# Value projection moved to the front on unscaled x, and small loads moved to other queues, in a hybrid decoder layer

### Which function is being tuned?

```python
def _rmsnorm(x, w):
    xf = x.astype(jnp.float32)
    y = xf * lax.rsqrt(jnp.mean(xf * xf, axis=-1, keepdims=True) + RMS_EPS)
    return (y * w.astype(jnp.float32)).astype(x.dtype)
...
    (a_q, a_k, a_v, a_f, s_z, s_xbc, s_dt, m_q, m_k, m_v, m_i, m_f, m_o, g_raw) = [
        h @ w for w in jnp.split(w_in, SPLIT_POINTS, axis=-1)]
    y_att = _forgetting_attention(a_q, a_k, a_v, a_f + att_f_bias)
    y_ssd = _ssd_mixer(s_z, s_xbc, s_dt, ssd_conv_w, ssd_conv_b, ssd_dt_bias, ssd_a_log, ssd_d, ssd_norm_w)
    y_ml = _mlstm_mixer(m_q, m_k, m_v, m_i, m_f, m_o, ml_conv_w, ml_conv_b, ml_i_bias, ml_f_bias, ml_norm_w)
...
    for layer in range(DEPTH):
        h = _rmsnorm(x, norm1_w[layer])
        x = x + _hybrid_mixer(h, w_in[layer], ...)
        h = _rmsnorm(x, norm2_w[layer])
        x = x + _hier_moe(h, ...)
    return _rmsnorm(x, final_norm_w)
```

### What does the change do?

Values are projected first, from x that is transposed and weighed but not divided by its root mean square; the row factor is applied when ScalarE copies the product out of its bank. TensorE then spreads the row factors over the partitions, and VectorE makes the scaled h from the weighed x behind units 3 and 5. The first half of block 0 is loaded by a transfer of its own. The small loads of parameters and biases move from the queues of ScalarE and SyncE to GpSimd's, behind the landing of that half, three narrow weight loads to ScalarE's, and the skip weights come as one row that GpSimd spreads out. The identity has a semaphore of its own.

```diff
-    qkv, xbc = blocks_of("aq") + blocks_of("ak") + blocks_of("av"), blocks_of("xbc")
-    order = [b for pair in zip(qkv, xbc) for b in pair] + qkv[len(xbc):] + blocks_of("z") + blocks_of("mo")
+    qk, xbc = blocks_of("aq") + blocks_of("ak"), blocks_of("xbc")
+    order = blocks_of("av") + [b for pair in zip(qk, xbc) for b in pair] + blocks_of("z") + blocks_of("mo")
...
-    follow[3].append(("small", 0))
-    follow[6].append(("sums", 0))
-    follow[10].append(("rows", 0))
+    follow[1].append(("scales", 0))
+    follow[4].append(("params", 0))
+    for t in range(2):
+        follow[3 + 2 * t].append(("scaled", t))
+    follow[9].append(("small", 0))
+    follow[12].append(("sums", 0))
+    follow[16].append(("rows", 0))
...
-                sp.dma_start(ring_at(n), weights_of(*source).rearrange("(c p) n -> p c n", p=P))\
-                    .then_inc(w_in_sem[n % RING], 16)
-                if n == RING - 1:
-                    for at in (0, 32):
-                        sp.dma_start(bias_raw[at:at + 6, :], gate_bias[0].rearrange("(r n) -> r n", r=6)).then_inc(bias_in, 16)
-
-                    col = 0
-                    for name, width, bias in (("af", 16, att_f_bias), ("dt", 16, ssd_dt_bias), ("mi", 4, ml_i_bias),
-                                          ("mf", 4, ml_f_bias)):
-                        sp.dma_start(wsm[:, :, col:col + width],
-                                      lay[:, COL[name]:COL[name] + width].rearrange("(c p) n -> p c n", p=P)).then_inc(gate_in, 16)
-                        sp.dma_start(bsm[:, col:col + width], bias[0:1, :].to_broadcast([P, width])).then_inc(gate_in, 16)
-                        col += width
-                    sp.dma_start(alog[:, :], ssd_a_log[0:1, :].to_broadcast([P, 16])).then_inc(gate_in, 16)
-                    for i in range(2):
-                        with nc.allow_non_contiguous_dma("eight values"):
-                            sp.dma_start(dsk[64 * i:64 * i + 64, :],
-                                          ssd_d[0:1, :].rearrange("a (c two) -> a c two", two=2)[:, :, i]
-                                          .to_broadcast([64, KC])).then_inc(gate_in, 16)
+                to, w = ring_at(n), weights_of(*source).rearrange("(c p) n -> p c n", p=P)
+                if n == 0:
+                    sp.dma_start(to[:, 0:2, :], w[:, 0:2, :]).then_inc(first_in, 16)
+                    to, w = to[:, 2:4, :], w[:, 2:4, :]
+                sp.dma_start(to, w).then_inc(w_in_sem[n % RING], 16)
...
             pool.memset(ident[:, :], 0.0).then_inc(consts, 1)
+            pool.wait_ge(consts, 1)
+            aff(ident[:, :], [[-1, P]], ALU.not_equal, 0, 1, 1.0).then_inc(ident_ready, 1)
+            pool.memset(eps[:, :], EPS).then_inc(consts, 1)
...
+            pool.wait_ge(first_in, 16)
+            rows = ((0, 8, ssd_conv_w[0].rearrange("k n -> (k n)"), 64),
+                    (0, 72, ssd_conv_b[0], 16), (0, 88, ssd_norm_w[0], 8), (0, 96, ml_norm_w[0], 8),
+                    (1, 0, ml_conv_w[0].rearrange("k n -> (k n)"), 64), (1, 64, ml_conv_b[0], 16),
+                    (1, 80, gate_bias[0], 24))
+            for i, r, src, n in rows:
+                pool.dma_start(prow[r:r + n, i, :], src.rearrange("(r p) -> r p", p=P)).then_inc(par_in, 16)
+            pool.dma_start(prow[104:112, 1, :], norm2_w[0].rearrange("(r p) -> r p", p=P)).then_inc(par_in, 16)
+            pool.dma_start(n2[:, :], norm2_w[0].rearrange("(p c) -> p c", p=P)).then_inc(par_in, 16)
+            for at in (0, 32):
+                pool.dma_start(bias_raw[at:at + 6, :], gate_bias[0].rearrange("(r n) -> r n", r=6)).then_inc(bias_in, 16)
+
+            pool.dma_start(drow[:, :], ssd_d[0:1, :].to_broadcast([P, 16])).then_inc(d_in, 16)
+            for col, n, bias in ((0, 16, att_f_bias), (16, 16, ssd_dt_bias), (32, 4, ml_i_bias), (36, 4, ml_f_bias)):
+                pool.dma_start(bsm[:, col:col + n], bias[0:1, :].to_broadcast([P, n])).then_inc(gate_in, 16)
+            pool.dma_start(alog[:, :], ssd_a_log[0:1, :].to_broadcast([P, 16])).then_inc(gate_in, 16)
             pool.wait_ge(consts, CONSTS)
+            pool.wait_ge(bias_ready, 1)
+            pool.wait_ge(d_in, 16)
+            for i in range(2):
+                pool.tensor_copy(dsk[64 * i:64 * i + 64, :],
+                                 drow[64 * i:64 * i + 64, :].rearrange("p (c two) -> p c two", two=2)[:, :, i])\
+                    .then_inc(dsk_ready, 1)
+                pool.wait_ge(dsk_ready, i + 1)
...
-            pe.wait_ge(consts, CONSTS)
+            pe.wait_ge(ident_ready, 1)
             pe.wait_ge(n1_in, 16)
             pe.transpose(SC[0][:, 224:232], prow[0:KC, 0, :], ident[0:KC, 0:KC]).then_inc(n1_turned, 1)
             for t in range(NT):
-                pe.wait_ge(x_norm, t + 1)
+                pe.wait_ge(x_in[t], 16)
                 for c in range(KC):
-                    mm = pe.transpose(HT_BANK[t][c // 4][:, P * (c % 4):P * (c % 4) + P], hN[:, t, P * c:P * c + P],
+                    mm = pe.transpose(HT_BANK[t][c // 4][:, P * (c % 4):P * (c % 4) + P], xs[:, t, P * c:P * c + P],
                                       ident[:, :])
                     if c % 4 == 3:
-                        mm.then_inc(h_turned, 1)
-            pe.wait_ge(n1_in, 16)
-            pe.wait_ge(par_in, PAR_IN)
-            for i, n in enumerate((104, 112)):
-                mm = pe.transpose(SC[0][:, 112 * i:112 * i + n], prow[0:n, i, :], ident[0:n, 0:n])
-            mm.then_inc(par_turned, 1)
+                        mm.then_inc(x_turned, 1)
+            pe.wait_ge(consts, CONSTS)
...
-                if u == 0:
+                if kind == "av":
+                    pe.wait_ge(x_lo, 2 * part + half + 1)
+                elif u == 8:
                     pe.wait_ge(h_lo, NT)
...
+                        elif kind == "av":
+                            x = [v[:, c, P * part:P * part + P] for v in (xH, xL)]
...
-                    if stage == "small":
-                        pe.wait_ge(gate_in, GATE_IN)
+                    if stage == "scales":
+
+                        for t in range(NT):
+                            pe.wait_ge(x_rstd, t + 1)
+                            pe.wait_ge(x_weighed, 1)
+                            pe.matmul(OB[0][:, P * t:P * t + P], ss[:, 4 + t:5 + t].to_broadcast([P, P]), ident[:, :],
+                                      start=True, stop=True).then_inc(scale_rows, 1)
+                    elif stage == "params":
+                        pe.wait_ge(n1_in, 16)
+                        pe.wait_ge(par_in, PAR_IN)
+                        for i, n in enumerate((104, 112)):
+                            mm = pe.transpose(SC[0][:, 112 * i:112 * i + n], prow[0:n, i, :], ident[0:n, 0:n])
+                        mm.then_inc(par_turned, 1)
+                    elif stage == "small":
+                        pe.wait_ge(small_in, 48)
...
+            def block_high_half(n, i):
+                c = (slice(0, KC // 2), slice(KC // 2, KC))[i]
+                act.activation(ring_parts[:, n % RING, 1, c, :], ring[:, n % RING, 0, c, :], ACT.Copy)\
+                    .then_inc(blk_hi, 1)
+
+            def block_high(n):
+                act.wait_ge(w_in_sem[n % RING], 16 * (n // RING + 1))
+                for i in range(2):
+                    block_high_half(n, i)
+
+            def x_high(t, half):
+                act.wait_ge(x_weighed, 2 * t + half + 1)
+                act.activation(xH[:, 4 * half:4 * half + 4, P * t:P * t + P], xw[:, 4 * half:4 * half + 4, P * t:P * t + P],
+                               ACT.Copy).then_inc(x_hi, 1)
+
+            def x_root(t):
                 act.wait_ge((x_sq, x_sq1)[t], 1)
                 act.activation(ss[:, 2 + t:3 + t], ss[:, t:t + 1], ACT.Sqrt, bias=eps[:, :], scale=1.0 / D)\
                     .then_inc(astep, 1)
 
-            def block_high(n):
-                act.wait_ge(w_in_sem[n % RING], 16 * (n // RING + 1))
-                for c in (slice(0, KC // 2), slice(KC // 2, KC)):
-                    act.activation(ring_parts[:, n % RING, 1, c, :], ring[:, n % RING, 0, c, :], ACT.Copy)\
-                        .then_inc(blk_hi, 1)
-
-            block_high(0)
-            for t in range(NT):
-                act.wait_ge(h_ready, 2 * t + 2)
-                act.activation(hH[:, :, P * t:P * t + P], hraw[:, :, P * t:P * t + P], ACT.Copy)\
-                    .then_inc(h_hi, 1)
-
-            act.wait_ge(par_ready, 3)
+            x_high(0, 0)
+            act.wait_ge(first_in, 16)
+            block_high_half(0, 0)
+            x_high(0, 1)
+            act.wait_ge(w_in_sem[0], 16)
+            block_high_half(0, 1)
+            x_high(1, 0)
+            x_root(0)
+            x_root(1)
+            x_high(1, 1)
+            for name, col, n in (("af", 0, 16), ("dt", 16, 16), ("mi", 32, 8)):
+                act.dma_start(wsm[:, :, col:col + n],
```

(148 more changed lines are left out.)

### What does the profiler show before the change?

The page is one execution under the profiler, slowest core; times in us unless marked ns, Lnnn a source line. Parts: engine busy times, 40 slices in busy tenths (PEclk is TensorE's granted clock), DMA queues, the critical chain, the costliest instruction groups (busy, mean ns, idle before and its releaser), DMA issues.

```text
span 1403.4 us, 26564 instructions
## 1 busy us (share of the span) xinstructions
PE 1120.9 (80%) x11193; PEld 805.7 (57%) x11193; DVE 539.9 (38%) x1254; ACT 338.9 (24%) x651; POOL 10.7 (1%) x34
## 2 busy tenths in 40 slices
PE   5999999999999888867767677677775777667764
PEld 5998999888878755544434443344443444434442
DVE  5775767976696641311221112211122111221112
ACT  4654665864634300100000000000000000000001
POOL 3000000000000000000000000000000000000000
PEclk9999999999999989998988888888898788988997
DMA  6555434444488789999999999999999999999995
GB/s 163 177 186 184 132 121 140 152 149 150 150 289 306 282 351 426 426 430 428 429 429 428 429 429 428 430 428 428 430 427 429 430 427 428 430 428 429 429 428 231
DMA packets 90798, 471.68 MB, mean 336 GB/s; under 512 B 12952, under 2 KB 45936, under 8 KB 67068
## 3 DMA queue, kind: packets, MB, share of 16 engines
q1 hardware_dynamic: 87912, 470.53, 83.4%
q10 hardware_dynamic: 2836, 0.45, 0.2%
HBM read 469.91 MB, written 1.05 MB: 336 GB/s over the span
## 4 chain that ended last, share of the span: by engine, by line
PE 48%; DMA 45%; DVE 3%; ACT 2%; issue 1%; SPq 0%; ACTq 0%; DVEq 0%
DMA ybuf<-in_w_up 27%; DMA ring<-in_w_up 17%; PE bank L939 10%; PE acc L712 9%; PE acc L714 8%; PE acc L713 8%; PE bank L916 3%; PE bank L960 2%; PE acc L970 1%; DVE ring_parts L1300 1%; DMA ring<-in_w_out 0%; PE acc L791 0%; SPq L569 0%; PE bank L947 0%; PE acc L873 0%
## 5 line engine op out<-in xcount | busy, mean ns | idle before, releaser
L1716 DVE SCALAR_TENSOR_TENSOR tmpu<-acc,bank 128x128 f32<-128x128 f32 x63 | 18.1, 288 | 646.2 <-ACT acc L1233 646.2
L939 PE MATMUL bank<-ybuf,acc 128*32 128x256 f32 x1344 | 198.1, 457 | 0.0
L1300 DVE TENSOR_TENSOR ring_parts<-ring,ring_parts 128x1024 fp32r<-128x1024 f32 x136 | 160.4, 1221 | 60.8 <-ACT ring_parts L1073 60.7
L712 PE MATMUL acc<-hbuf_parts,ring_parts 128*128 128x256 f32 x512 | 148.8, 291 | 5.4 <-DVE hbuf_parts L1317 5.4
L1073 ACT ACTIVATE ring_parts<-ring 128x1024 fp32r<-128x1024 f32 x136 | 135.9, 1049 | 54.4 <-DMA ring<-in_w_branch 31.0
L713 PE MATMUL acc<-hbuf_parts,ring_parts 128*128 128x256 f32 x512 | 145.9, 285 | 0.0
L714 PE MATMUL acc<-hbuf_parts,ring_parts 128*128 128x256 f32 x512 | 145.8, 285 | 0.0
L1231 ACT ACTIVATE cbm<-bank 128x256 f32<-128x256 f32 x63 | 24.1, 383 | 500.0 <-PE bank L939 500.0
L939 PE MATMUL bank<-hbuf,acc 128*32 128x256 f32 x672 | 100.3, 460 | 45.3 <-DMA ybuf<-in_w_up 45.3
L939 PE MATMUL bank<-ring,acc 128*32 128x256 f32 x1344 | 97.8, 451 | 46.7 <-DMA ring<-in_w_up 45.0
L939 PE MATMUL bank<-gbuf,acc 128*32 128x256 f32 x672 | 97.8, 452 | 45.0 <-DMA ybuf<-in_w_up 45.0
(11 more groups left out here) (360 smaller groups left out, 1571.9 us busy)
## 6 DMA issues: line engine op xcount, KB each, us to landing
ybuf<-in_w_up SPq DMA_DIRECT2D x41, 2048.0 KB, 37.8
ring<-in_w_in SPq DMA_DIRECT2D x52, 1024.0 KB, 5.2
ring<-in_w_gate SPq DMA_DIRECT2D x21, 2048.0 KB, 33.5
ring<-in_w_up SPq DMA_DIRECT2D x21, 2048.0 KB, 38.0
mbuf<-in_w_down SPq DMA_DIRECT2D x21, 2048.0 KB, 35.7
ring<-in_w_down SPq DMA_DIRECT2D x21, 2048.0 KB, 36.4
hbuf<-in_w_gate SPq DMA_DIRECT2D x20, 2048.0 KB, 33.4
ybuf<-in_w_down SPq DMA_DIRECT2D x20, 2048.0 KB, 36.0
```

Of the source, the lines that this page charges most:

```text
L712: pe.matmul(to, ah, bh, start=start, stop=False)
L939: mm = pe.matmul(GUB[32 * g:32 * g + 32, T * j:T * j + T], xg[:, c, 32 * j:32 * j + 32], w, start=(c == 0), stop=(c == KC - 1))
L1300: dve.tensor_tensor(ring_parts[:, n % RING, 0, c, :], ring[:, n % RING, 0, c, :], ring_parts[:, n % RING, 1, c, :].bitcast(F32), ALU.subtr ...
L1716: dve.scalar_tensor_tensor(gt1[:, j, :, :], tht[:, j, :, :], 1.0, tr[:, :, 0:64], ALU.add, ALU.mult)\
```

### How long did it take before?

| | |
|---|---|
| median of 3 runs | 1405.73 us (1405.45 to 1406.88) |
| profiled execution | 1405.19 us, span 1403.4 us |
| mean granted TensorE clock | 0.915 |
| busy share PE, DVE, ACT, POOL | 80%, 38%, 24%, 1% |
| DMA | 471.68 MB, mean 336 GB/s |

### What happened to the run time?

Run time went down by 0.53%.

The changed kernel takes 1398.26 us (median of 5 runs, 1397.59 to 1399.91) against 1405.73 us for the kernel before (5 runs, 1405.45 to 1406.99). The ratio is 0.9947, 95% interval 0.9936 to 0.9959. That is 7.5 us less.

A forecast was written before the change was run, and what follows sets the result against it. The prediction took the serial work before TensorE's first product as the bound, with TensorE busy without a gap afterwards. First product 8.5 us earlier, less 1, 0.5 and 0.5 us, gives net 6.5 us: 1399.2 us, range 1395 to 1404.

The forecast's parts named there:

- That a start some microseconds earlier shifts the whole rest: Expert loads behind the trunk: they start when the trunk frees buffers, so an earlier start should shift everything after it.
- First product at 10.8 us: Kernel start: block 0's first half in at 8.6 us, then its split; first product at about 10.8, 8.5 us earlier.
- About 1 us given back for the second token tile and the second half of the block: First units: second token tile and block 0's second half now share VectorE with them, costing about 1 us.
- 0.5 us for the products that spread the row scales, 0.5 us for the parameter transposes: TensorE's stream: two products spreading row scales cost 0.5 us; parameter transposes, formerly in an idle stretch, cost 0.5 us.
- The slow clock is paid either way: TensorE's first products: their slow clock, 0.21 us where later ones have 0.12, is paid before and after the change.
- VectorE's two extra multiplies hide: VectorE: two extra multiplies by the scale, about 2.4 us, fall where it was busy 14.93 of 25 us and hide.
- The way to a slower kernel, GpSimd's loads at over 2 us each: Seventeen small loads queue behind the first block, parameters or gate biases come late, convolutions stall; 1410 us; slower 0.07.
- The net forecast, 6.5 us: Whole kernel: first product 8.5 us earlier, less 1, 0.5 and 0.5 us given back; net 6.5 us.

### Why was the prediction right in its outcome, and where its steps missed?

**Main cause.** TensorE's first product waits for less. Values can be projected from x that is only transposed and weighed, because the row scale can be applied when the product is read, and a value unit needs one token tile and half of the features, where the query unit that came first before needed both tiles and all features. The first product came at 10.07 instead of 19.30 us. At the first read of the z projections (z below) 6.99 us of that were left and at the last scaling of the output 7.18 us, and the kernel went from 1405.73 to 1398.26 us. With the new order alone, early constants and moved loads undone, it took 1399.93 us beside 1405.63 us; with early constants, split first block and moved loads alone, in the old order, 1402.92 us. The order gives 5.7 us, the rest 2.7 us; together they gave 7.5 us, where the sum is 8.4 us. With the order alone the first product came 6.8 us sooner: 2.6 us because the transposes no longer stand behind root, reciprocal and scaling (7.29 and 9.89 us), and 4.2 us because VectorE has less to weigh and split between transposes and first product (5.19 and 9.41 us). The values first with x still scaled was not run, so these two are told apart by the traces and not by a run.

**That a start some microseconds earlier shifts the whole rest:** right. The gain was 7.0 us at z, 6.7 us at the gates and 7.2 us at the end, in which the expert loads keep the DMA queues full for 800 us. They start when the trunk frees their buffers, so they came earlier with it.

**First product at 10.8 us:** mechanism right, size off by 0.7 us. The first half of block 0 was put at 8.6 us; ScalarE was already splitting it at 7.37 us. VectorE, which had x and the block to split, set the start.

**About 1 us given back for the second token tile and the second half of the block:** the second tile cost nothing. The second half does cost a wait of 0.8 us where the products run at full rate, as in the kernel with the new order alone (13.70 to 14.72 us between two products that are else 0.23 us apart). In the changed kernel's profile it was covered: the products ran at half rate until 13.19 us, and TensorE worked on without a wait from 10.07 to 17.12 us. So this loss and the clock's overlap and are not to be added.

**0.5 us for the products that spread the row scales, 0.5 us for the parameter transposes:** the first place cost 1.0 us, about 0.4 us of products (0.37 us in a second profile, where no wait followed) and 0.6 us in which TensorE waited for block 1; the second 0.2 us.

**"The slow clock is paid either way":** this step was wrong, though it left the forecast standing. Products at half rate cost 1.8 us before and 2.6 us in the changed kernel's profile: 1.1 us of it in a stretch at 45 us that a second profile of the same kernel lacked, and 1.5 us at the start, of which 0.6 us is left when the wait that it covers is taken off (3.39 us from the first to the ninth product, 2.82 us in the kernel with the new order alone). With TensorE and ScalarE waiting for all of GpSimd's constants again, the first product at 12.48 us, it was nothing: its first products ran 0.23 us apart at once. The runs tell what TensorE did before. In the kernel before it stood idle from about 14 us until 19.30 us, and the granted clock fell to half in that gap (1.00 from 15 to 17 us, 0.55 from 17 to 19 us). With the transposes at 7.3 us and the products at 12.48 us it was idle for 1.5 to 1.6 us and the clock stayed, in two kernels. The changed kernel, with its transposes at 4.5 us, was idle for 1.9 to 2.1 us, and in the second profile the clock fell to half (1.2 GHz) from 11 to 14.5 us, when the products had already run at full rate for 1 us. The profile of the kernel with later narrow loads, which starts alike, shows the same. Whether the longer gap or the earlier transposes decide this is not shown. The Trainium skill's "TensorE: Matmul & The Clock Gate", in Part 1, on the clock gate, says that the clock is halved by default and activity releases it; the idle gap and the fall in the kernel before agree with it. The start of that trace doesn't show it: from 4 to 6 us the granted clock reads 1.00 with TensorE idle.

So starting 2.4 us sooner than the kernel with the new order alone brought only 0.2 to 1.2 us at z (136.10 and 135.14 us in two profiles, against 136.30 us).

**VectorE's two extra multiplies hide:** right. They run at 21.68 and 30.00 us, 1.2 us each, while TensorE works on without a gap.

**The way to a slower kernel, GpSimd's loads at over 2 us each:** did not come. GpSimd issues each in 0.51 to 0.67 us, all of them by 17.3 us; the parameter transposes ran at 26.35 us without waiting.

**Not seen:** the three narrow loads on ScalarE's queue, 2.06 us of issue ahead of block 1's split. With all constants waited for, block 1's first product came 1.2 us later with them than with the loads on SyncE's queue (20.49 and 19.30 us, same first product), and z 1.4 us later. In the changed kernel their cost depends on when TensorE comes to block 1: in the first profile it waited about 0.6 us there, in the second not at all, and a kernel that issues them behind the split was then only 0.06 us ahead.

The net forecast, 6.5 us, was 1 us short of 7.5 us. The start was 0.7 us better. On the way to z 2.2 us were given back where 2.0 us were allowed, but in other places: 0.8 us net for products at half rate, 1.0 us for the row scales and the wait behind them, 0.2 us each for the parameter transposes and the small gate products. That the total came out close is partly luck. The last 0.2 us to 7.18 us and the 0.3 us from there to 7.5 us are less than single profiles differ by.

### What carries over to other kernels?

A per-row factor of the left operand need not be ready before the matmul: put the projection whose result is read with a scale first, and the norm's roots run beside it. Let the first unit need as little as it can: one token tile and half of the features took 4.2 us off the way from the first transpose to the first product. Count such a gain from the first product and follow it at marks that both kernels share, since here 2.2 of 9.2 us went to extra products, a wait for block 1 and products at half rate. Before moving small loads to an engine's queue, look at what stands behind them on that engine: three issues ahead of a split made the next block's first product 1.2 us later in one kernel and 0.06 us in another, where TensorE came there later.

### What did the runs show of the hardware?

- A kernel whose first product came 2.4 us later (12.48 against 10.07 us) reached the z projections only 0.2 to 1.2 us later. Its products ran 0.23 us apart from the start and the earlier one's 0.43 us apart for 3 us or more.
- A TensorE at half rate can hide a wait: at full rate it stood 0.8 us for the second half of block 0, at half rate not at all in one profile and about 0.3 us in another (12.32 us and not 11.98 us for the seventh product).
- In the first profile of the changed kernel the products from 10.07 to 13.19 us start 0.43 us apart while the granted clock of the stretch from 10 to 15 us reads 1.00; in the second profile it reads 0.66 there. The slow products are 0.63 us long in both. There the spacing of the products shows what the reading does not.
- Where the slow stretch falls changes from one execution to the next (10.07 to 13.2 us and 44.7 to 47.3 us in one, 11.1 to 14.5 us alone in another). z came 1.0 us apart in the two, with the same program.
- The same issue of one load on ScalarE's queue (the router weights) took 0.60 to 1.17 us over the seven profiles, and both of these values in two profiles of one program.
